# Reordering the emission of a state-space scan: stages cut into phases and interleaved

## The chip, the cores and the metric

The kernel runs on all 8 cores of one Trainium2 chip. Each core computes one of the eight sequences of the batch with the same program; no core talks to another. The metric is device time in microseconds (us) of the slowest core. The program is written with one instruction stream per engine and explicit semaphores.

## What is computed

The reference is one layer of a hybrid network on x of shape (8, 4096, 1024): a feed-forward block (`silu(a)*b`, inner width 2816), a mixer, a second feed-forward block, a final norm. The change touches only the chunked state-space scan of the mixer (24 heads of 64, 4 groups of 6 heads, state size 128):

```python
xd = xs * dt                                    # per head
scores = einsum('bclgn,bcmgn->bcglm', Cc, Bc)
M = scores * exp(segsum(a))                     # lower triangle
y_diag = einsum('bcgrlm,bcmgrp->bclgrp', M, xd)
states = einsum('bcmgn,bcmgrp->bcgrpn', Bc, xd * decay_states)
carry = carry * chunk_decay + states            # scan over the chunks
y_off = einsum('bclgn,bcgrpn->bclgrp', Cc, prev) * decay_out
y = (y_diag + y_off + d_skip * xs) * silu(z)    # then an rmsnorm per group
```

## The kernel before

A core walks its sequence in 8 tiles of 512 positions. For each tile the phases follow one another: norm and transposes, feed-forward 1, norm, mixer, norm, feed-forward 2, store. Weights stream through a ring of three 1 MB slots filled by SyncE's queue. In the mixer come the input projections with a convolution (L501 to L561), a small pooling branch (L570 to L589), then the scan, twelve groups of transposes (L697) and the output projection (L447, 128 matmuls of 512 columns).

The scan runs over 16 items of a tile, `items = (m, g)`: 4 chunks m of 128 positions, 4 groups g. Engines execute in the order in which `P.op` is called; a helper works out each semaphore wait from the buffers named in `reads` and `writes`. A PSUM bank is exclusive: who reads it counts as a writer, so two readers of a bank wait for each other. Double buffers are indexed by `ig = i % 2`.

The steps of an item, with the letters that the text uses (lines of the kernel before):

| letter | engine, line | what | letter | engine, line | what |
|---|---|---|---|---|---|
| R | VectorE L623 | rhsD = a * triangle, both inputs in SBUF | M | TensorE L643 | 6 matmuls MT, xd into bank 2 |
| U | TensorE L628, L629 | f32 matmuls of rhsD, banks 0 and 1 | N | TensorE L647 | C times state_bf, bank 3 |
| X | ScalarE L631 | exp of banks 0 and 1 | K | TensorE L650 | B times xdd, bank 7 |
| W | GpSimd L633 | MT = exp * smk, SBUF only | A | VectorE L654 | yt from bank 2 |
| T | TensorE L610, L612 | transposes into bank 4 + ig | B | VectorE L657 | t1 from bank 3 |
| D, E, F | VectorE L616, L618, L620 | xd, xdd, xsD from that bank | C | VectorE L660 | state += bank 7 |
| V | ScalarE L622 | btok from that bank | S | ScalarE L662 | state_bf |
| d | GpSimd L640 | state *= chunk decay, SBUF only | G, H | GpSimd L663, L665 | yt + t1, times silu(z), SBUF only |
| smk | VectorE L601 | once per chunk, masked scores | Q | ScalarE L668 to L675 | norm of the group |

`stage_a(i)` is T, D, E, F, V, R, U, X, W; `stage_b(i)` is d, M, N, K, A, B, C, S, G, H, Q. The order written is stage_a(0), stage_a(1), then for each i: stage_b(i), stage_a(i+2), with the smk of a new chunk (prep_s) ahead of the stage_a of its first item. So each engine's queue before, for one turn of the loop: VectorE A, B, C of i, then D, E, F, R of i+2; TensorE M, N, K of i, then T, U of i+2; GpSimd d, G, H of i, then W of i+2; ScalarE S, Q of i, then V, X of i+2.

Of the kernel before, what the change touches and what calls it, by code (L numbers as in the profile page):

```python
# [137 lines left out]
def build_program(ntiles=8, stage=3):  # L138
# [23 lines left out]
    with ExitStack() as st:  # L162
# [123 lines left out]
        def pb(b):  # L286
            return [b_bank[b]]
# [198 lines left out]
        def mixer(t):  # L486
# [115 lines left out]
                                                             in1=tri.unsqueeze(1).broadcast_to([128, 4, 128]), op=ALU.mult),  # L602
                     reads=pb(6) + [b_cst], writes=[b_smk[i2]])

            def stage_a(m, g, ig):
                i2 = m % 2
                hs = slice(g * 6, (g + 1) * 6)
                bk = 4 + ig
                pst = bank(bk).bitcast(BF16)
                P.op("pe", [(lambda e, q=q, m=m, g=g, pst=pst: e.transpose(out=pst[:, q * 128:(q + 1) * 128], in_=xsT(3 * g + q, m), identity=ident[:]))  # L610
                            for q in range(3)] +
                           [lambda e, m=m, g=g, pst=pst: e.transpose(out=pst[:, 384:512], in_=BTm(g, m), identity=ident[:])],  # L612
                     reads=b_gT[3 * g:3 * g + 3] + [b_gT[12 + g], b_ident], writes=pb(bk))
                px = pst[:, 0:384].rearrange("p (h d) -> p h d", h=6)
                bc6 = lambda ap: ap.unsqueeze(2).broadcast_to([128, 6, 64])
                P.op("dve", lambda e, m=m, hs=hs, ig=ig, px=px: e.tensor_tensor(out=xd[ig][:], in0=px, in1=bc6(h24(dtv, m)[:, hs]), op=ALU.mult),  # L616
                     reads=pb(bk) + [b_dtc], writes=[b_xd[ig]])
                P.op("dve", lambda e, m=m, hs=hs, ig=ig, px=px: e.tensor_tensor(out=xdd[ig][:], in0=px, in1=bc6(h24(dts, m)[:, hs]), op=ALU.mult),  # L618
                     reads=pb(bk) + [b_dtc], writes=[b_xdd[ig]])
                P.op("dve", lambda e, hs=hs, ig=ig, px=px: e.tensor_tensor(out=xsD[ig][:], in0=px, in1=bc6(dsk_bc[:, hs]), op=ALU.mult),  # L620
                     reads=pb(bk) + [b_small], writes=[b_xsD[ig]])
                P.op("act", lambda e, ig=ig, pst=pst: e.copy(out=btok[ig][:], in_=pst[:, 384:512]), reads=pb(bk), writes=[b_btok[ig]])  # L622
# [13 lines left out]

            def stage_b(m, g, ig):
                hs = slice(g * 6, (g + 1) * 6)
                stg = state[:, hs, :]
                P.op("pool", lambda e, stg=stg, m=m, hs=hs: e.tensor_tensor(  # L640
                    out=stg, in0=stg, in1=h24(cdec, m)[:, hs].unsqueeze(2).broadcast_to([128, 6, 64]), op=ALU.mult),
                    reads=[b_state[g], b_dtc], writes=[b_state[g]])
                P.op("pe", [(lambda e, r=r, ig=ig: e.matmul(bank(2)[:, r * 64:(r + 1) * 64], lhsT=MTt[ig][:, r, :], rhs=xd[ig][:, r, :],  # L643
                                                            start=True, stop=True)) for r in range(6)],
                     reads=[b_MT[ig], b_xd[ig]], writes=pb(2))
                sbf = state_bf[:, hs, :].rearrange("p h d -> p (h d)")
                P.op("pe", lambda e, g=g, m=m, sbf=sbf: e.matmul(bank(3, 384), lhsT=CTm(g, m), rhs=sbf, start=True, stop=True),  # L647
                     reads=b_gT[16:20] + [b_statebf[g]], writes=pb(3))
# [145 lines left out]
```

How the kernel before makes its waits and increments, by code:

```python
                def body(engine, stream=stream):  # L126
                    for waits, fns, inc in stream:
                        for k, v in waits:
                            engine.wait_ge(self._semh(k), v)
                        n = len(fns)
                        for i, f in enumerate(fns):
                            ins = f(engine)
                            if i == n - 1 and inc is not None:
                                ins.then_inc(self._semh(inc[0]), inc[1])
```

## Time and profile before

| | value |
|---|---|
| three runs, us | 5488.95, 5717.18, 5717.33; median 5717.18 |
| profiled execution, us | 5484.76 |
| its span on the slowest core (core 1), us | 5483.2 |
| spans of the eight cores, us | 5456.1 to 5483.2 |
| busy share: TensorE, VectorE, ScalarE, GpSimd | 62%, 28%, 25%, 20% |
| mean granted TensorE clock | 0.796 |
| scan loop of tile 3 (2575 to 2720): mean granted clock | 0.60 |
| start of one L640 to the next in that loop | 10.24 us, and 10.89 to 10.98 us in each fourth turn |

The busy shares are means over phases that follow one another, and say little of the scan: its phases have to be read from the timeline. The clock is given as a share of full speed. Its two levels seen here are 1.00 (2.4 GHz) and 0.50 (1.2 GHz); a window's value between them is a mixture.

### The profile page before, as it was taken

The page shows a single profiled execution, that of the slowest core. Times are in us where ns is not written, and L with a number is a line of the kernel's source. Part 1 is how long each engine was busy: PE and PEld are TensorE (multiplying, and loading weights), DVE is VectorE, ACT ScalarE, POOL GpSimd, SP SyncE. Part 2 cuts the span into 40 slices and gives each one's busy share as a digit, 9 for nine tenths or more (in the row PEclk, how much of TensorE's full clock was granted, in tenths as well). Part 3 has the DMA queues.
Part 4 walks back from the last instruction along what each step waited for, and adds up shares of the span by engine and source line. Part 5 has one row for each costly group of instructions (what it writes and reads, how often), then busy time and mean ns, then how long its engine had stood idle before and what let it go on. Part 6 is the DMA issues. An engine that isn't in the chain of part 4 may idle for free.

```text
span 5483.2 us, 48888 instructions; the slowest of 8 cores (5456.1 to 5483.2 us)
## 1 busy us (share of the span) xinstructions
PE 3419.8 (62%) x15572; PEld 1606.8 (29%) x15572; DVE 1513.5 (28%) x2380; ACT 1384.7 (25%) x2733; POOL 1089.6 (20%) x1085
## 2 busy tenths in 40 slices
PE   2470637675486746676476755877466764767557
PEld 0120323232242323233233322333233332323223
DVE  1100531124312432115311243114321153113431
ACT  0000531124212432115311242114221152113321
POOL 1101240013300242002400143002410033001430
PEclk7675869887698867898598876988688976988769
DMA  9999922331033201332033310232023310333103
GB/s 144 155 162 116 155 36 100 120 119 46 31 104 138 99 13 62 127 127 70 1 111 123 104 46 31 104 146 102 2 75 114 127 70 8 115 112 111 39 31 119
DMA packets 133135, 495.94 MB, mean 90 GB/s; under 512 B 11902, under 2 KB 64274, under 8 KB 88850
## 3 DMA queue, kind: packets, MB, share of 16 engines
q1 hardware_dynamic: 65730, 408.73, 21.5%
q0 software_dynamic: 67152, 84.07, 11.6%
q8 instruction: 130, 2.13, 0.2%
q14 instruction: 123, 1.01, 0.1%
HBM read 543.28 MB, written 65.06 MB: 111 GB/s over the span
## 4 chain that ended last, share of the span: by engine, by line
PE 48%; issue 16%; DVE 13%; DMA 11%; POOL 8%; ACT 3%; DVEq 0%; POOLq 0%; ACTq 0%; SPq 0%
PE PS L447 15%; PE PS L474 9%; PE PS L471 9%; DMA sb_ring<-scr_f_b 6%; DVE sb_scr L514 5%; PE PS L628 5%; POOL sb_xt L459 4%; PE PS L558 2%; PE PS L629 2%; POOL sb_state L640 2%; DVE sb_rhsD L623 2%; DMA sb_ring<-w_ada 2%; PE PS L501 2%; PE PS L425 1%; DMA sb_xt<-x 1%
## 5 line engine op out<-in xcount | busy, mean ns | idle before, releaser
L474 PE MATMUL PS<-sb_hT,sb_ring 128*128 128x512 bf16 x2816 | 690.4, 389 | 184.3 <-DMA sb_ring<-scr_f_b 183.5
L628 PE MATMUL PS<-sb_rhsD,sb_cst 128*128 128x512 f32 x256 | 259.5, 1117 | 752.5 <-DVE sb_rhsD L623 604.4
L459 POOL TENSOR_TENSOR sb_xt<-sb_xt,sb_scr 128x512 f32<-128x512 f32 x192 | 239.9, 1265 | 2456.1 <-DVE sb_scr L456 2442.1
L471 PE MATMUL PS<-sb_hT,sb_ring 128*128 128x512 bf16 x2816 | 693.8, 391 | 22.0 <-DVE sb_hT L435 11.4
L447 PE MATMUL PS<-sb_ring,sb_gT 128*128 128x512 bf16 x2816 | 620.6, 383 | 24.9 <-DVE sb_gT L480 17.2
L480 DVE TENSOR_TENSOR sb_gT<-sb_scr,PS 128x512 bf16<-128x512 f32 x352 | 242.2, 688 | 1251.0 <-PE PS L474 1202.4
L425 PE MATMUL PS<-sb_ident,sb_yn 128*128 128x128 bf16 x768 | 85.1, 310 | 706.8 <-DVE sb_yn L419 706.8
L478 ACT ACTIVATE sb_scr<-PS 128x512 f32<-128x512 f32 x352 | 210.2, 597 | 1173.1 <-PE PS L471 1172.9
L474 PEld LDWEIGHTS PS<-sb_hT,sb_ring 128*128 128x128 bf16 x2816 | 275.2, 100 | 552.7 <-issue 254.5
L456 DVE TENSOR_TENSOR sb_scr<-PS,sb_gate_bc 128x512 f32<-128x512 f32 x192 | 130.6, 691 | 1094.2 <-PE PS L447 868.8
L514 DVE SCALAR_TENSOR_TENSOR sb_scr<-sb_scr,sb_vecs 128x512 f32<-128x512 f32 x480 | 355.6, 762 | 162.8 <-ACT sb_scr L510 128.2
L471 PEld LDWEIGHTS PS<-sb_hT,sb_ring 128*128 128x128 bf16 x2816 | 281.4, 100 | 377.4 <-issue 68.9
L633 POOL TENSOR_TENSOR sb_MT<-sb_expD,sb_smk 128x768 bf16<-128x768 f32 x128 | 235.0, 1836 | 765.9 <-PE PS L650 385.5
L447 PEld LDWEIGHTS PS<-sb_ring,sb_gT 128*128 128x128 bf16 x2816 | 276.4, 99 | 369.1 <-issue 61.1
L412 ACT ACTIVATE sb_yn<-sb_xt 128x1024 bf16<-128x1024 f32 x96 | 101.4, 1056 | 968.1 <-POOL sb_xt L459 832.4
L501 PE MATMUL PS<-sb_hT,sb_ring 128*128 128x512 bf16 x1280 | 298.0, 393 | 10.7 <-ACT sb_scr L510 10.3
L628 PEld LDWEIGHTS PS<-sb_rhsD,sb_cst 128*128 128x128 f32 x256 | 63.1, 306 | 777.1 <-issue 777.1
L425 PEld LDWEIGHTS PS<-sb_ident,sb_yn 128*128 128x128 bf16 x768 | 79.7, 145 | 718.4 <-issue 718.4
L447 PE MATMUL PS<-sb_ring,sb_ymT 128*128 128x512 bf16 x1024 | 232.5, 391 | 6.1 <-DVE sb_ymT L705 5.2
L517 POOL COPY sb_halo<-sb_scr 128x3 f32<-128x3 f32 x160 | 105.6, 660 | 524.2 <-ACT sb_scr L510 524.2
L558 PE MATMUL PS<-sb_ring,sb_hT 128*128 128x512 bf16 x768 | 178.8, 389 | 38.2 <-ACT sb_sz L561 22.4
L654 DVE TENSOR_TENSOR sb_yt<-PS,sb_xsD 128x384 f32<-128x384 f32 x128 | 71.4, 557 | 428.2 <-PE PS L643 428.2
(131 smaller groups left out, 3703.7 us busy)
## 6 DMA issues: line engine op xcount, KB each, us to landing
sb_ring<-scr_f_a SPq DMA_DIRECT2D x80, 1024.0 KB, 6.6
sb_ring<-scr_f_b SPq DMA_DIRECT2D x80, 1024.0 KB, 4.9
sb_ring<-scr_f_o SPq DMA_DIRECT2D x80, 1024.0 KB, 5.4
sb_ring<-scr_m_o SPq DMA_DIRECT2D x32, 1024.0 KB, 4.8
sb_ring<-scr_m_xs SPq DMA_DIRECT2D x24, 1024.0 KB, 6.1
sb_ring<-scr_m_z SPq DMA_DIRECT2D x24, 1024.0 KB, 5.2
sb_ring<-w_ada POOLq DMA_DIRECT2D x18, 1024.0 KB, 20.0
sb_xt<-x POOLq DMA_DIRECT2D x32, 512.0 KB, 10.5
```

The costliest lines, as they stand in the source:

```text
L425: P.op("pe", [(lambda e, m=m, kc=kc, hb=hb: e.transpose(out=bank_bf(hb)[:, m * 128:(m + 1) * 128], in_=xn[:, m, kc * 128:(kc + 1) * 128], ...
L447: fns.append(lambda e, m=m, n=n, kk=kk, k=k, v=v: e.matmul(bank(m * 2 + n), lhsT=lhs[:, k, m * 128:(m + 1) * 128], rhs=v[:, kk, n * 512:(n ...
L459: P.op("pool", lambda e, m=m, n=n, tmp=tmp: e.tensor_tensor(out=xt[:, m, n * 512:(n + 1) * 512], in0=xt[:, m, n * 512:(n + 1) * 512], in1= ...
L471: P.op("pe", [(lambda e, kc=kc, va=va, jo=jo, ba=ba: e.matmul(bank(ba), lhsT=va[:, kc, jo * 128:(jo + 1) * 128], rhs=hT[:, kc, :], start=( ...
L474: P.op("pe", [(lambda e, kc=kc, vb=vb, jo=jo, bb_=bb_: e.matmul(bank(bb_), lhsT=vb[:, kc, jo * 128:(jo + 1) * 128], rhs=hT[:, kc, :], star ...
L478: P.op("act", lambda e, sa=sa, ba=ba: e.activation(out=sa[:, 0:512], in_=bank(ba), func=AF.Silu), reads=pb(ba), writes=[b_scr[2 + j % 2]])
L480: P.op("dve", lambda e, sa=sa, bb_=bb_, j=j: e.tensor_tensor(out=gT[:, j, :], in0=sa[:, 0:512], in1=bank(bb_), op=ALU.mult), reads=pb(bb_) ...
L501: P.op("pe", [(lambda e, kc=kc, v=v, q=q, bk=bk: e.matmul(bank(bk), lhsT=v[:, kc, q * 128:(q + 1) * 128], rhs=hT[:, kc, :], start=(kc == 0 ...
L514: P.op("dve", lambda e, raw=raw, acc=acc, cc=cc, k=k: e.scalar_tensor_tensor(out=acc[:, 0:512], in0=raw[:, k:k + 512], scalar=convw_fm[:, ...
L558: P.op("pe", [(lambda e, kc=kc, v=v, m=m, bk=bk: e.matmul(bank(bk), lhsT=hT[:, kc, m * 128:(m + 1) * 128], rhs=v[:, kc, :], start=(kc == 0 ...
L628: P.op("pe", [lambda e, rflat=rflat: e.matmul(bank(0), lhsT=ustr, rhs=rflat[:, 0:512], start=True, stop=True), lambda e, rflat=rflat: e.ma ...
L633: P.op("pool", lambda e, ig=ig, i2=i2, g=g: e.tensor_tensor(out=MTt[ig][:], in0=expD[ig][:], in1=smk[i2][:, g, :].unsqueeze(1).broadcast_t ...
```

## The change

The work of each item is the same, with the same instructions and buffers. `stage_a` is cut into a1 (R, U, X), a2_pe (T) and a2_rest (D, E, F, V, W); `stage_b` into state_decay (d), b_pe (M, N, K), b_dve (A, B, C, S) and b_tail (G, H, Q). They are called in this order:

```diff
-            for i in range(min(LOOK, len(items))):
-                emit_a(i)
-            for i, (m, g) in enumerate(items):
-                stage_b(m, g, i % 2)
-                if i + LOOK < len(items):
-                    emit_a(i + LOOK)
+            for i in range(2):
+                emit_a1(i)
+                a2_pe(*items[i], i % 2)
+                a2_rest(*items[i], i % 2)
+            state_decay(*items[0])
+            for i, (m, g) in enumerate(items):
+                ig = i % 2
+                if i + 2 < NI:
+                    emit_a1(i + 2)
+                b_pe(m, g, ig)
+                if i + 2 < NI:
+                    a2_pe(*items[i + 2], ig)
+                b_dve(m, g, ig)
+                if i + 1 < NI:
+                    state_decay(*items[i + 1])
+                b_tail(m, g, ig)
+                if i + 2 < NI:
+                    a2_rest(*items[i + 2], ig)
```

`emit_a1` calls prep_s (smk) for a new chunk and then a1. The queues after, for one turn: VectorE R of i+2, then A, B, C of i, then D, E, F of i+2; TensorE U of i+2, M, N, K of i, T of i+2; GpSimd d of i+1, G, H of i, W of i+2; ScalarE X of i+2, S, Q of i, V of i+2. No DMA is issued in the scan, and none is moved.

## Rows read from the trace of the kernel before

**Rows 1.** timeline: start us, us, engine line op; one loop cycle of tile 3.
```profile
2701.33 0.55 DVE L660 TENSOR_TENSOR sb_state<-sb_state,PS 128x384 f32<-128x384 f32 x1 [2.42 <-POOL sb_state L640]
...
2703.59 0.95 DVE L623 TENSOR_TENSOR sb_rhsD<-sb_dtc,sb_cst 128x768 f32<-128x768 f32 x1
...
2704.80 2.05 PE L628 MATMUL PS<-sb_rhsD,sb_cst 128*128 128x512 f32 x2 [5.95 <-DVE sb_rhsD L623]
...
2707.80 0.81 ACT L631 ACTIVATE sb_expD<-PS 128x768 f32<-128x768 f32 x1 [2.48 <-PE PS L629]
...
2708.13 0.56 DVE L654 TENSOR_TENSOR sb_yt<-PS,sb_xsD 128x384 f32<-128x384 f32 x1 [3.58 <-PE PS L643]
...
2708.60 0.55 DVE L657 TENSOR_TENSOR sb_t<-PS,sb_dtc 128x384 f32<-128x384 f32 x1
...
2708.81 1.80 POOL L633 TENSOR_TENSOR sb_MT<-sb_expD,sb_smk 128x768 bf16<-128x768 f32 x1 [5.65 <-PE PS L650]
2710.57 0.83 POOL L640 TENSOR_TENSOR sb_state<-sb_state,sb_dtc 128x384 f32<-128x384 f32 x1
2711.36 1.00 POOL L663 TENSOR_TENSOR sb_yt<-sb_yt,sb_t 128x384 f32<-128x384 f32 x1
2711.57 0.56 DVE L660 TENSOR_TENSOR sb_state<-sb_state,PS 128x384 f32<-128x384 f32 x1 [2.42 <-POOL sb_state L640]
...
2712.49 0.91 POOL L665 TENSOR_TENSOR sb_yt<-sb_yt,sb_sz 128x384 f32<-128x384 f32 x1
```

**Rows 2.** timeline: the last two items of tile 3.
```profile
2718.37 0.56 DVE L654 TENSOR_TENSOR sb_yt<-PS,sb_xsD 128x384 f32<-128x384 f32 x1 [3.58 <-PE PS L643]
...
2725.53 0.91 POOL L665 TENSOR_TENSOR sb_yt<-sb_yt,sb_sz 128x384 f32<-128x384 f32 x1
```

**Rows 3.** timeline: VectorE releases an idle GpSimd.
```profile
2555.01 0.69 DVE L574 SCALAR_TENSOR_TENSOR sb_pooledT<-sb_scr,sb_upool 128x512 bf16<-128x512 f32 x1 [5.26 <-POOL sb_scr L570]
2555.84 0.20 POOL L585 COPY sb_upool<-sb_upool 128x16 f32<-128x16 f32 x1 [0.93 <-DVE sb_pooledT L574]
```

**Rows 4.** timelines, cores 1, 7, 1: VectorE and GpSimd on SBUF together.
```profile
660.08 0.95 DVE L623 TENSOR_TENSOR sb_rhsD<-sb_dtc,sb_cst 128x768 f32<-128x768 f32 x1
660.13 2.55 POOL L633 TENSOR_TENSOR sb_MT<-sb_expD,sb_smk 128x768 bf16<-128x768 f32 x1 [9.47 <-ACT sb_expD L631]
...
1273.06 1.80 POOL L633 TENSOR_TENSOR sb_MT<-sb_expD,sb_smk 128x768 bf16<-128x768 f32 x1 [12.52 <-ACT sb_expD L631]
1273.14 2.53 DVE L623 TENSOR_TENSOR sb_rhsD<-sb_dtc,sb_cst 128x768 f32<-128x768 f32 x1
...
1208.54 0.76 DVE L514 SCALAR_TENSOR_TENSOR sb_scr<-sb_scr,sb_vecs 128x512 f32<-128x512 f32 x1 [10.67 <-ACT sb_scr L510]
1208.57 0.19 POOL L517 COPY sb_halo<-sb_scr 128x3 f32<-128x3 f32 x1 [21.08 <-ACT sb_scr L510]
```

**Rows 5.** timeline: the first items of tile 3.
```profile
2563.38 2.04 PE L628 MATMUL PS<-sb_rhsD,sb_cst 128*128 128x512 f32 x2 [3.49 <-DVE sb_rhsD L623]
...
2566.75 0.56 DVE L616 TENSOR_TENSOR sb_xd<-PS,sb_dtc 128x384 bf16<-128x384 bf16 x1 [3.63 <-PE PS L612]
...
2568.73 2.43 POOL L633 TENSOR_TENSOR sb_MT<-sb_expD,sb_smk 128x768 bf16<-128x768 f32 x1 [12.69 <-DVE sb_xsD L620]
...
2572.97 0.56 DVE L654 TENSOR_TENSOR sb_yt<-PS,sb_xsD 128x384 f32<-128x384 f32 x1 [3.48 <-PE PS L643]
```

**Rows 6.** windows: length, busy time (instructions) by engine, PEclk, DMA share, GB/s.
```profile
2560.00:2563.00 3.00, 0.00 (x0) 0.00 (x0) 2.79 (x5) 1.50 (x4) 0.00 (x0) 1.00 0.73 306
2563.00:2566.00 3.00, 2.62 (x4) 1.31 (x5) 0.12 (x1) 0.00 (x0) 0.00 (x0) 0.51 0.00 0
2705.00:2708.00 3.00, 3.00 (x11) 1.57 (x12) 0.00 (x0) 0.52 (x3) 0.00 (x0) 0.50 0.00 0
2733.00:2763.00 30.00, 29.50 (x128) 12.87 (x128) 0.33 (x1) 0.09 (x1) 0.00 (x0) 0.93 0.31 106
```

**Rows 7.** line 628: min/median/max ns of one matmul record.
```profile
L628 PE MATMUL PS<-sb_rhsD,sb_cst x256: 592/1061/1193, 654.9 to 5265.7; 128*128 128x512 f32 x128
```

More of the change, by code:

```diff
@@ L603, in prep_s, with a1 @@
                      reads=pb(6) + [b_cst], writes=[b_smk[i2]])
-            def stage_a(m, g, ig):
-                i2 = m % 2
+            bc6 = lambda ap: ap.unsqueeze(2).broadcast_to([128, 6, 64])
+            def a1(m, g, ig):
                 hs = slice(g * 6, (g + 1) * 6)
[L608 to L622, printed above, removed]
                 P.op("dve", lambda e, ig=ig, m=m, hs=hs: e.tensor_tensor(
@@ L632, in stage_a, with a2_pe, a2_rest @@
                      reads=pb(0) + pb(1), writes=[b_expD[ig]])
+            def a2_pe(m, g, ig):
+                bk = 4 + ig
+                pst = bank(bk).bitcast(BF16)
+                P.op("pe", [(lambda e, q=q, m=m, g=g, pst=pst: e.transpose(out=pst[:, q * 128:(q + 1) * 128], in_=xsT(3 * g + q, m), identity=ident[:]))
+                            for q in range(3)] +
+                           [lambda e, m=m, g=g, pst=pst: e.transpose(out=pst[:, 384:512], in_=BTm(g, m), identity=ident[:])],
+                     reads=b_gT[3 * g:3 * g + 3] + [b_gT[12 + g], b_ident], writes=pb(bk))
+            def a2_rest(m, g, ig):
+                i2 = m % 2
+                hs = slice(g * 6, (g + 1) * 6)
+                bk = 4 + ig
+                pst = bank(bk).bitcast(BF16)
+                px = pst[:, 0:384].rearrange("p (h d) -> p h d", h=6)
+                P.op("dve", lambda e, m=m, hs=hs, ig=ig, px=px: e.tensor_tensor(out=xd[ig][:], in0=px, in1=bc6(h24(dtv, m)[:, hs]), op=ALU.mult),
+                     reads=pb(bk) + [b_dtc], writes=[b_xd[ig]])
+                P.op("dve", lambda e, m=m, hs=hs, ig=ig, px=px: e.tensor_tensor(out=xdd[ig][:], in0=px, in1=bc6(h24(dts, m)[:, hs]), op=ALU.mult),
+                     reads=pb(bk) + [b_dtc], writes=[b_xdd[ig]])
+                P.op("dve", lambda e, hs=hs, ig=ig, px=px: e.tensor_tensor(out=xsD[ig][:], in0=px, in1=bc6(dsk_bc[:, hs]), op=ALU.mult),
+                     reads=pb(bk) + [b_small], writes=[b_xsD[ig]])
+                P.op("act", lambda e, ig=ig, pst=pst: e.copy(out=btok[ig][:], in_=pst[:, 384:512]), reads=pb(bk), writes=[b_btok[ig]])
                 P.op("pool", lambda e, ig=ig, i2=i2, g=g: e.tensor_tensor(
@@ L635, in stage_a, with state_decay @@
                     reads=[b_expD[ig], b_smk[i2]], writes=[b_MT[ig]])
-            def stage_b(m, g, ig):
+            def state_decay(m, g):
                 hs = slice(g * 6, (g + 1) * 6)
@@ L642, in stage_b, with b_pe @@
                     reads=[b_state[g], b_dtc], writes=[b_state[g]])
+            def b_pe(m, g, ig):
+                hs = slice(g * 6, (g + 1) * 6)
                 P.op("pe", [(lambda e, r=r, ig=ig: e.matmul(bank(2)[:, r * 64:(r + 1) * 64], lhsT=MTt[ig][:, r, :], rhs=xd[ig][:, r, :],
@@ L651, in stage_b, with b_dve @@
                      reads=[b_btok[ig], b_xdd[ig]], writes=pb(7))
+            def b_dve(m, g, ig):
+                hs = slice(g * 6, (g + 1) * 6)
+                stg = state[:, hs, :]
                 ytg = yt[:, hs, :]
-                ytgf = ytg.rearrange("p h d -> p (h d)")
                 P.op("dve", lambda e, ytg=ytg, ig=ig: e.tensor_tensor(out=ytg, in0=bank(2, 384).rearrange("p (h d) -> p h d", h=6),
@@ L662, in stage_b, with b_tail @@
                 P.op("act", lambda e, stg=stg, hs=hs: e.copy(out=state_bf[:, hs, :], in_=stg), reads=[b_state[g]], writes=[b_statebf[g]])
+            def b_tail(m, g, ig):
+                hs = slice(g * 6, (g + 1) * 6)
+                ytg = yt[:, hs, :]
+                ytgf = ytg.rearrange("p h d -> p (h d)")
                 P.op("pool", lambda e, ytg=ytg: e.tensor_tensor(out=ytg, in0=ytg, in1=t1[:], op=ALU.add),
@@ L678, in mixer, with emit_a1 @@
             items = [(m, g) for m in range(MT) for g in range(4)]
-            LOOK = 2
+            NI = len(items)
             done_s = set()
-            def emit_a(i):
+            def emit_a1(i):
                 m, g = items[i]
@@ L686, in emit_a @@
                     done_s.add(m)
-                stage_a(m, g, i % 2)
-            for i in range(min(LOOK, len(items))):
-                emit_a(i)
-            for i, (m, g) in enumerate(items):
-                stage_b(m, g, i % 2)
-                if i + LOOK < len(items):
-                    emit_a(i + LOOK)
+                a1(m, g, i % 2)
+            for i in range(2):
[3 more added lines that the diff above has]
+            state_decay(*items[0])
+            for i, (m, g) in enumerate(items):
+                ig = i % 2
[10 more added lines that the diff above has]
+                    a2_rest(*items[i + 2], ig)
             for cc in range(12):
```

## The prediction

> **What bounds the kernel now.** I read the busy shares first: no engine is full, because the phases of a tile follow one another. So only the scan's own stretch counts, and its limit must be a chain. In its timeline [rows 1] follow one cycle from a state addition C to the next: C starts at 2701.33, R at 2703.59 (2.26 later, with D, E, F between), U at 2704.80 (1.21), X at 2707.80 (3.00), W at 2708.81 (1.01), d at 2710.57 (1.76), the next C at 2711.57 (1.00). The sum is 10.24 us, the distance between turns, so this chain is closed and every engine on it waits for the others. The reader is to see the idle time in front of C, 2.42 us "<-POOL sb_state L640": the state addition waits for the decay d, which is queued on GpSimd behind W, and W belongs to a later item. Behind C in turn stand D to R of that later item's successor.
>
> The last two items have no stage a behind them. From A of item 14 (2718.37) to H of item 15 (2725.53) is 7.16 [rows 2]. From the first A (2572.97, [rows 5]) to that H the scan of tile 3 takes 152.56 us, and eight tiles do the same.
>
> **The change, part by part.** No instruction is added or taken away. The gain can only come from the loop's chain, and the start and end of each scan have to be priced too. R, U and so on are the letters of the step table.
>
> *d moved ahead.* It is now queued right behind W of the turn before and ahead of G. C no longer waits for it. I cost it at nothing: its 0.83 lies in the time in which GpSimd waits for B. If that cover were gone, C would again be late by up to d's length.
>
> *R and U moved ahead of b.* VectorE's order is now R, A, B, C, D, E, F, R. A needs M, and M is queued on TensorE behind U. From the rows: R to U 1.21, U to A 3.33 (2704.80 to 2708.13, where M also stood behind U), A to B 0.47, B to C and C to D also 0.47 (no wait is left there, so I take the same step), D to the next R 2.26 less 0.47, which is 1.79. The loop of VectorE and TensorE is 1.21 + 3.33 + 0.47 × 3 + 1.79 = 7.74 us [rows 1]. U's wait for X of the turn before ends long before. T is queued ahead of D's need: D starts 4.74 after U.
>
> *V behind Q.* V of i+2 and X of i+3 stand on ScalarE behind Q, which waits for H. In the rows H starts 4.36 after A (2712.49 less 2708.13) before; now it starts 2.29 after A, as the next part shows. Cost nothing: Q is finished before the next U is.
>
> *W behind H, and R beside W.* This is the part that decides. B starts 0.47 after A and lasts 0.55; an idle GpSimd starts 0.14 after the VectorE instruction that releases it (2555.01 + 0.69 to 2555.84, [rows 3]). So G starts 1.16 after A. G to H is 1.13 (2711.36 to 2712.49). H lasts 0.91, and instructions without a wait between them start about 0.04 before the end of the last one (W to d, 1.76 for 1.80). W thus starts 1.16 + 1.13 + 0.87 = 3.16 after A. The next R is due 3.20 after A. They collide in every turn, and both read two operands in SBUF. What that costs stands in [rows 4]: where W began 0.08 before R, W took its 1.80 and R took 2.53 instead of 0.95, and ended 0.81 after W (1275.67 and 1274.86); where R began 0.05 before W, R took its 0.95 and W 2.55. One waits for the other, whole. Who begins first wins, and the third pair shows the edge: a GpSimd copy that began 0.03 after a VectorE instruction took 0.19, without a wait. My W is 0.04 ahead of R, on GpSimd's side of that edge, so I let W win. Then R ends at 3.16 + 1.80 + 0.81 = 5.77 after A, U starts 0.26 after R's end (2703.59 + 0.95 to 2704.80), and the next A 3.33 later: a turn of 9.36 us, not 7.74. The turns with an smk cost no more, since smk lies in the time in which R waits.
>
> The Trainium skill has the rule for this (GPSIMD Engine Reference, section 1, Specifications): GpSimd shares its SBUF interfaces with VectorE, and contends with VectorE instructions that have two SBUF inputs. The trace agrees for R. A to F each read a PSUM bank, and in [rows 1] B (0.55) lies beside W (1.80), both at full speed. The page does not say who is served first; by it alone either order could be.
>
> *The start.* R0 takes the place of D0: U0 starts 1.79 earlier than 2563.38, at 2561.59. But T0 is now behind U0 on TensorE, so D0 starts 3.37 after U0 (2563.38 to 2566.75, [rows 5]) and R1 1.79 later, U1 1.21 later: 6.37 after U0. W0 is due 5.35 after U0 (2568.73), 0.19 after R1, and loses: no cost. W1 is due 4.01 after U1 (3.00 + 1.01) and R2 5.16 after U1, so W1 wins, and R2 ends 4.01 + 1.80 + 0.81 = 6.62 after U1. U2 follows 0.26 and A0 another 3.33 later: 10.21 after U1. A0 is at 2561.59 + 6.37 + 10.21 = 2578.17, which is 5.20 late. Against that stands the clock: the granted clock was still 1.00 in 2560 to 2563, after dense projections, and 0.51 in 2563 to 2566, where U0 runs now [rows 6]. With U0 1.79 earlier, 1.41 us of it lie at the high level. A record of U took 592 ns at least and 1061 in the middle [rows 7], so the high level halves it nearly, and I take 1.41 off. Bounds: 0 and 1.45. Start: 3.79 late.
>
> *The end.* Thirteen turns, not fourteen, carry an R. After A13, W15 runs from 3.16, d15 from 4.92, G14 from 5.71 (0.79 behind d), H14 from 6.84, G15 from 7.71, H15 from 8.84. Behind H15 nothing changes.
>
> *The sum.* A tile: 3.79 + 13 × 9.36 + 8.84 = 134.31 against 152.56, so 18.25 less, and 146.0 for eight. The profiled execution took 5484.76, which gives 5339 us, 2.7% less. That execution agrees with the lowest of the three runs shown; their median is 1.0424 times as long. A run that is longer by the same factor would show 5565. I keep the profiled scale for the forecast and let the range reach there. About 2% is what a measurement of this kernel can tell from no change.
>
> **The rivals.**
>
> *R wins.* My 0.04 is the difference of seven steps, each read to 0.01, and the R rows leave open everything between 0.08 before and 0.05 after. If R begins first, ten turns take 7.74, and the three with an smk, where R is 0.65 later, still 9.36. A tile takes 3.79 + 105.48 + 8.84 = 118.11, 34.45 less: 5209 us.
>
> *R is served only behind d.* When W ends, d is already queued (0.04 before the end), while R waits. No row shows a waiting VectorE instruction with GpSimd work back to back. If d goes first, each turn grows by 0.79 to 10.15, the start too: 145.37 a tile, 7.19 less, 5427 us, within 2%. For it: GpSimd's next instruction starts before the last has ended. Against it: the waiting side was served first where the roles were reversed, W behind R.
>
> *The clock rises in the loop.* TensorE ran U at 0.50 (2705 to 2708, [rows 6]), after an idle of 5.95. Its work is 4.29 a turn (10.24 less 5.95), so a turn of 9.36 leaves 5.07 idle: shorter, but still longer than the work. If all of U ran at the high level, 1.45 less a turn, 7.91, gives 5188 us. The rule of the Trainium skill is that the engine's default clock is 1.2 GHz and that activity brings it to 2.4 (TensorE: Matmul & The Clock Gate, Part 1); this trace shows both levels, and no U at the high level in the loop of tile 3.
>
> *Slower: the clock does not rise behind the scan.* The 128 matmuls of the output projection took 29.50 at 0.93 [rows 6]. If they stayed at 0.50 they would take 54.9, 25.4 more a tile, 203 in all, so 5542 us, 1% slower. It decides from 72% of that stage at the low level (18.25 of 25.4). Against it: the loop gets denser, and transposes still stand between.
>
> **How the numbers follow.** W wins and R comes next 0.50; R wins 0.22; R behind d 0.15; high clock in the loop 0.05; slower by the clock 0.04; 0.04 for a mixture or for a scan whose end is hidden. Leaving out both ends of the list, the range is 5200 to 5570: the low end just under R wins, the high end the longer runs of the likeliest case. Its own range on the profiled scale is 5325 to 5360, from the bounds of the start and 0.1 a turn. Faster by over 2% (under 5375 on the profiled scale): R wins, high clock and nearly all of the likeliest case, 0.71. Within 2%: 0.25. Slower: 0.04.
>
> **What the changed profile would show.** C with no wait for d. Turns near 9.36 with R about 2.6 long, beginning inside W, and no longer turn at a new chunk; R at 0.95 and W at 2.4 or more, with turns of 7.74 and three longer ones, if R wins; R over 3.3 if d goes first. The first A about 3.8 later behind smk. I am wrong if G starts later than 0.14 behind B, if GpSimd rather than R is late in the loop, or if the phases outside the scan change their length.

## The result and the profile after

| | before | after |
|---|---|---|
| median of all runs, us (number of runs) | 5650.44 (10) | 5370.12 (9) |
| lowest and highest run, us | 5477.76, 5862.61 | 5327.7, 5722.1 |
| profiled execution, us | 5484.76 | 5339.27 |
| its span on the slowest core, us | 5483.2 | 5337.7 |
| ratio of the times, 95% interval | | 0.9751 [0.9708, 0.9795] |

The change makes the kernel 2.5% faster. In some executions of either kernel the four cores of one die, or all eight, have a lower granted clock and the time is some per cent longer (5722.1 of the runs after is one); ratios and readings below leave those out, medians don't.

Steps keep their letters; the line numbers of the changed kernel are R L609, U L614/615, X L617, T L623/625, D, E, F L634/636/638, V L640, W L641, d L648, M, N, K L654/658/661, A, B, C L668/671/674, S L676, G, H L682/684, Q L687 to 694, smk L601. From the page of the changed kernel, its busy time and the groups of R and W (busy us, mean ns of one, idle time before):

```profile
PE 3385.7 (63%) x15322; PEld 1608.9 (30%) x15572; DVE 1656.6 (31%) x2380; ACT 1383.0 (26%) x2733; POOL 1167.6 (22%) x1085
...
L609 DVE TENSOR_TENSOR sb_rhsD<-sb_dtc,sb_cst 128x768 f32<-128x768 f32 x128 | 278.3, 2174 | 0.0
...
L641 POOL TENSOR_TENSOR sb_MT<-sb_expD,sb_smk 128x768 bf16<-128x768 f32 x128 | 236.7, 1849 | 84.0 <-DVE sb_xsD L638 65.0
```

R took 960 ns on the mean before (948 in the middle) and takes 2174 now, for the same shape. The extra 1214 ns are no work, and the page has them as busy time: VectorE's share rose from 28 to 31% while its work stayed the same. The idle time ahead of R is 0.0, since the profile books the wait inside the instruction. The timeline of core 4 shows one turn of tile 3:

```profile
2549.83 0.56 DVE L668 TENSOR_TENSOR sb_yt<-PS,sb_xsD 128x384 f32<-128x384 f32 x1 [3.58 <-PE PS L654]
...
2550.77 0.54 DVE L674 TENSOR_TENSOR sb_state<-sb_state,PS 128x384 f32<-128x384 f32 x1
2550.99 0.99 POOL L682 TENSOR_TENSOR sb_yt<-sb_yt,sb_t 128x384 f32<-128x384 f32 x1 [4.06 <-DVE sb_t L671]
...
2552.13 0.91 POOL L684 TENSOR_TENSOR sb_yt<-sb_yt,sb_sz 128x384 f32<-128x384 f32 x1
...
2553.00 1.80 POOL L641 TENSOR_TENSOR sb_MT<-sb_expD,sb_smk 128x768 bf16<-128x768 f32 x1
2553.02 2.60 DVE L609 TENSOR_TENSOR sb_rhsD<-sb_dtc,sb_cst 128x768 f32<-128x768 f32 x1
2554.76 1.54 POOL L648 TENSOR_TENSOR sb_state<-sb_state,sb_dtc 128x384 f32<-128x384 f32 x1
2555.87 2.04 PE L614 MATMUL PS<-sb_rhsD,sb_cst 128*128 128x512 f32 x2 [5.08 <-DVE sb_rhsD L609]
...
2559.20 0.56 DVE L668 TENSOR_TENSOR sb_yt<-PS,sb_xsD 128x384 f32<-128x384 f32 x1 [3.58 <-PE PS L654]
```

From A (L668) to A is 9.37 us; in [rows 1] a cycle was 10.24. C (L674) follows B with no wait; before it waited 2.42 for d. W starts 3.17 behind A, R 3.19, so W is ahead by 0.02. R ends at 2555.62, 0.82 behind W's end at 2554.80. d began at 2554.76 and took 1.54 instead of 0.83: it ended 0.68 behind R.

Means over the eight tiles of all eight cores, in us, from start to start:

| | before | after | predicted |
|---|---|---|---|
| smk of the first chunk to the first A | 13.3 | 16.7 | 3.79 more |
| first A to the last H | 152.9 | 130.6 | 130.5 |
| smk to the last H, sum of eight tiles | 1329.1 | 1178.3 | 146.0 less |

So the scans give back 150.8 us. The stretches between one scan and the next kept their length (465 to 479 us each, 471 and 470 on the mean). The start of tile 3 on core 4:

```profile
2504.21 0.69 DVE L601 TENSOR_TENSOR sb_smk<-PS,sb_cst 128x512 f32<-128x512 f32 x1 [2.43 <-PE PS L599]
...
2506.02 1.10 PE L614 MATMUL PS<-sb_rhsD,sb_cst 128*128 128x512 f32 x2 [1.92 <-DVE sb_rhsD L609]
...
2521.56 0.56 DVE L668 TENSOR_TENSOR sb_yt<-PS,sb_xsD 128x384 f32<-128x384 f32 x1 [3.58 <-PE PS L654]
```

The first U took 1.10 where [rows 5] have 2.04. Windows of the same core (length, busy time and instructions of TensorE, its weight loads, VectorE, ScalarE and GpSimd, granted clock, DMA share, GB/s) show why, then the loop, then the output projection behind it:

```profile
2504.00:2507.00 3.00, 1.08 (x5) 0.53 (x4) 1.56 (x2) 1.67 (x3) 0.00 (x0) 1.00 0.82 328
...
2521.00:2641.00 120.00, 52.45 (x218) 28.93 (x217) 72.89 (x94) 40.46 (x104) 67.02 (x52) 0.61 0.00 1
...
2660.00:2690.00 30.00, 27.75 (x128) 12.44 (x129) 1.59 (x4) 0.64 (x1) 0.25 (x1) 0.99 0.33 109
```

The first U runs at the high level (1.00, 2.4 GHz). The loop is at 0.61, as before (0.60). The projection is at 0.99, where [rows 6] have 0.93.

Two turns went the other way by themselves. One of them, core 4, tile 1, same columns as the timeline above:

```profile
1323.25 0.56 DVE L668 TENSOR_TENSOR sb_yt<-PS,sb_xsD 128x384 f32<-128x384 f32 x1 [3.58 <-PE PS L654]
...
1325.86 0.91 POOL L684 TENSOR_TENSOR sb_yt<-sb_yt,sb_sz 128x384 f32<-128x384 f32 x1 [0.45 <-POOL sb_yt L682]
1326.44 1.14 DVE L609 TENSOR_TENSOR sb_rhsD<-sb_dtc,sb_cst 128x768 f32<-128x768 f32 x1
1326.72 2.52 POOL L641 TENSOR_TENSOR sb_MT<-sb_expD,sb_smk 128x768 bf16<-128x768 f32 x1
...
1331.17 0.56 DVE L668 TENSOR_TENSOR sb_yt<-PS,sb_xsD 128x384 f32<-128x384 f32 x1 [3.59 <-PE PS L654]
```

H sat idle for 0.45 and began 2.61 behind A, not 2.30. W was thus 0.28 behind R, W took 2.52, and the turn 7.92. R took 1.14 and not 0.95: it ended 0.81 behind H, in whose time it began. On each of the eight cores 76 of the 128 R take 2.6, and the same two turns, in tiles 1 and 7, go this way (R 1.12 to 1.14, W 2.52 to 2.53, turn 7.89 to 7.92). So these two belong to their places in the program and are not chance. Why H is late there was not looked for.

### The profile page after: what moved, and what is told of

It reads as the page before. It is cut to its first block, busy times and chain, and to the rows that moved or that the text cites. A ratio compares the mean times of both kernels' runs of the same rounds, so it can differ in the third digit from the quotient of the medians.

```text
span 5337.7 us, 48542 instructions; the slowest of 8 cores (5293.6 to 5337.7 us)
## 1 busy us (share of the span) xinstructions
PE 3385.7 (63%) x15322; PEld 1608.9 (30%) x15572; DVE 1656.6 (31%) x2380; ACT 1383.0 (26%) x2733; POOL 1167.6 (22%) x1085
## 4 chain that ended last, share of the span: by engine, by line
PE 49%; DVE 17%; issue 14%; DMA 11%; POOL 5%; ACT 3%; DVEq 0%; POOLq 0%; ACTq 0%; another core or an unknown queue 0%; SPq 0%
PE PS L447 15%; PE PS L471 9%; PE PS L474 9%; DMA sb_ring<-scr_f_b 6%; DVE sb_scr L514 6%; DVE sb_rhsD L609 5%; PE PS L614 5%; POOL sb_xt L459 4%; PE PS L558 2%; PE PS L615 2%; DMA sb_ring<-w_ada 2%; PE PS L501 2%; PE PS L425 2%; DMA sb_xt<-x 1%; DVE sb_xdd L636 1%
## 5 line engine op out<-in xcount | busy, mean ns | idle before, releaser
L474 PE MATMUL PS<-sb_hT,sb_ring 128*128 128x512 bf16 x2752 | 681.5, 388 | 195.2 <-DMA sb_ring<-scr_f_b 191.8
L471 PE MATMUL PS<-sb_hT,sb_ring 128*128 128x512 bf16 x2752 | 687.7, 391 | 30.6 <-DVE sb_hT L435 17.3
L614 PE MATMUL PS<-sb_rhsD,sb_cst 128*128 128x512 f32 x256 | 251.7, 1085 | 598.5 <-DVE sb_rhsD L609 590.7
L456 DVE TENSOR_TENSOR sb_scr<-PS,sb_gate_bc 128x512 f32<-128x512 f32 x192 | 130.5, 690 | 1095.4 <-PE PS L447 866.9
L514 DVE SCALAR_TENSOR_TENSOR sb_scr<-sb_scr,sb_vecs 128x512 f32<-128x512 f32 x480 | 355.0, 761 | 168.6 <-ACT sb_scr L510 133.0
L501 PE MATMUL PS<-sb_hT,sb_ring 128*128 128x512 bf16 x1256 | 295.4, 394 | 11.9 <-ACT sb_scr L510 9.2
L609 DVE TENSOR_TENSOR sb_rhsD<-sb_dtc,sb_cst 128x768 f32<-128x768 f32 x128 | 278.3, 2174 | 0.0
L641 POOL TENSOR_TENSOR sb_MT<-sb_expD,sb_smk 128x768 bf16<-128x768 f32 x128 | 236.7, 1849 | 84.0 <-DVE sb_xsD L638 65.0
L614 PEld LDWEIGHTS PS<-sb_rhsD,sb_cst 128*128 128x128 f32 x256 | 61.2, 297 | 624.4 <-issue 624.4
L682 POOL TENSOR_TENSOR sb_yt<-sb_yt,sb_t 128x384 f32<-128x384 f32 x128 | 127.3, 994 | 445.7 <-DVE sb_t L671 445.7
L517 POOL COPY sb_halo<-sb_scr 128x3 f32<-128x3 f32 x160 | 102.8, 642 | 531.6 <-ACT sb_scr L510 531.6
```

Source lines behind the costliest of these rows:

```text
L471: P.op("pe", [(lambda e, kc=kc, va=va, jo=jo, ba=ba: e.matmul(bank(ba), lhsT=va[:, kc, jo * 128:(jo + 1) * 128], rhs=hT[:, kc, :], start=( ...
L474: P.op("pe", [(lambda e, kc=kc, vb=vb, jo=jo, bb_=bb_: e.matmul(bank(bb_), lhsT=vb[:, kc, jo * 128:(jo + 1) * 128], rhs=hT[:, kc, :], star ...
L501: P.op("pe", [(lambda e, kc=kc, v=v, q=q, bk=bk: e.matmul(bank(bk), lhsT=v[:, kc, q * 128:(q + 1) * 128], rhs=hT[:, kc, :], start=(kc == 0 ...
L514: P.op("dve", lambda e, raw=raw, acc=acc, cc=cc, k=k: e.scalar_tensor_tensor(out=acc[:, 0:512], in0=raw[:, k:k + 512], scalar=convw_fm[:, ...
L609: P.op("dve", lambda e, ig=ig, m=m, hs=hs: e.tensor_tensor(out=rhsD[ig][:], in0=h24(av, m)[:, hs].unsqueeze(2).broadcast_to([128, 6, 128]) ...
L641: P.op("pool", lambda e, ig=ig, i2=i2, g=g: e.tensor_tensor(out=MTt[ig][:], in0=expD[ig][:], in1=smk[i2][:, g, :].unsqueeze(1).broadcast_t ...
```

## The experiments

The theory to test: the loop of the changed kernel is R, U, A, and is 9.4 long only because W holds R back. Rival one: d's early place is what pays, and the rest of the new order adds nothing. Rival two: TensorE at the low clock is the floor, and R's wait costs little. Ratios are times over the kernel before, on the same chip.

**One part alone: the early decay.** The old order of stage a and stage b, with d by itself ahead:

```diff
+            state_decay(*items[0])
             for i, (m, g) in enumerate(items):
                 b_pe(m, g, ig); b_dve(m, g, ig)
+                if i + 1 < NI:
+                    state_decay(*items[i + 1])
                 b_tail(m, g, ig)
                 if i + 2 < NI:
                     old_a(i + 2)      # T, D, E, F, V, R, U, X, W
```

> The old order of stages (stage a whole behind stage b); only the decay d of item i+1 is emitted ahead of G of item i. My theory: with d off the path the loop is R, U, M, A to F, R as in the changed kernel, 7.74 us a turn, and because W now waits for X (8.42 after A) it lies beside A and B and not beside R. The start stays as before (first A 13.2 behind smk). Turns 7.8, with an smk 8.4, a scan 38 us shorter than before per tile: about 5180 us, ratio 0.947, faster than the change itself. Rival: the gain needs R and U ahead of b, and moving d alone gives the old 10.24 or at most the changed kernel's 9.37: ratio 0.975 or more.

Measured: 0.9613 [0.9589, 0.9637], turns of 8.38, and the first A 13.2 behind smk. This one edit gives 3.9%, more than the whole change, but not the 7.8 us that I expected. In the timeline of its core 5 W comes late:

```profile
2490.88 0.91 POOL L687 TENSOR_TENSOR sb_yt<-sb_yt,sb_sz 128x384 f32<-128x384 f32 x1
...
2491.98 1.06 PE L615 MATMUL PS<-sb_rhsD,sb_cst 128*128 128x256 f32 x2
...
2492.17 0.52 ACT L690 ACTIVATE sb_yn<-sb_yt 128x384 bf16<-128x384 f32 x1 [4.94 <-POOL sb_yt L687]
...
2493.46 0.62 ACT L697 ACTIVATE sb_yn<-sb_yt,sb_stat 128x384 bf16<-128x384 f32 x1
...
2494.13 0.81 ACT L617 ACTIVATE sb_expD<-PS 128x768 f32<-128x768 f32 x1
...
2495.21 1.80 POOL L644 TENSOR_TENSOR sb_MT<-sb_expD,sb_smk 128x768 bf16<-128x768 f32 x1 [3.41 <-DVE sb_state L677]
```

U's last matmul ended at 2493.04, and X (L617) could have run then. It began 1.09 later, because it stands in ScalarE's queue behind Q (L690 to 697) and V (L640), and Q had waited 4.94 for H (L687). The loop of this kernel is W, d, G, H, Q, V, X, W. That was a reading so far, and was put to its own test below.

The late W then meets R, which I had not expected here. The next turn, with A at 2501.41:

```profile
2503.59 1.80 POOL L644 TENSOR_TENSOR sb_MT<-sb_expD,sb_smk 128x768 bf16<-128x768 f32 x1 [3.08 <-ACT sb_expD L617]
2504.60 1.61 DVE L609 TENSOR_TENSOR sb_rhsD<-sb_dtc,sb_cst 128x768 f32<-128x768 f32 x1
2505.35 1.54 POOL L651 TENSOR_TENSOR sb_state<-sb_state,sb_dtc 128x384 f32<-128x384 f32 x1
```

W begins 2.18 behind A and R 3.19, so R waits 0.66 for W, and d waits for R. These 0.66 are the distance from 7.73 to 8.38. On cores 4 to 7, 242 of the 448 R of the loop take over 1.5.

**The other part alone: R and U ahead, d in its old place.**

```diff
-            state_decay(*items[0])
...
                 if i + 2 < NI:
                     emit_a1(i + 2)
+                state_decay(m, g)
                 b_pe(m, g, ig)
...
                 b_dve(m, g, ig)
-                if i + 1 < NI:
-                    state_decay(*items[i + 1])
```

> The changed kernel with d put back to its old place, directly ahead of b of its own item. GpSimd's queue is W, d, G, H in both cases, and W ends about 4.97 after A, long before the next C. My theory: no difference from the change, turns of 9.37, ratio 0.975. Rival: it is the early d that brought the gain, and the turns go back to 10.2: ratio 0.995.

Measured: 0.9776 [0.9753, 0.9798], turns of 9.37. The timeline of its core 7:

```profile
2546.58 1.81 POOL L641 TENSOR_TENSOR sb_MT<-sb_expD,sb_smk 128x768 bf16<-128x768 f32 x1
2546.60 2.60 DVE L609 TENSOR_TENSOR sb_rhsD<-sb_dtc,sb_cst 128x768 f32<-128x768 f32 x1
2548.34 1.55 POOL L648 TENSOR_TENSOR sb_state<-sb_state,sb_dtc 128x384 f32<-128x384 f32 x1
```

The loop is the same line for line, since d stands right behind W in either order. Once W is behind H, the two ways of calling d differ only at the ends of a scan: the last gap is 3.22 here and 2.63 in the changed kernel, and the first A comes 0.3 later (cores 4 to 7). Together that is 1.4 us a tile, 0.2%. In the changed kernel the early call of d is worth nearly nothing; nearly all its gain comes from the rest of the order, and part of what that could give is lost to R's wait.

**The suspected wait taken away: R reads the triangle from PSUM.** The triangle `tri` is written once a tile into spare columns of a PSUM bank by one matmul with the identity. R then has one operand in SBUF and one in PSUM; nothing is moved in the order.

```diff
+            P.op("pe", lambda e: e.matmul(bank(7)[:, 384:512], lhsT=identf, rhs=tri, start=True, stop=True),
+                 reads=[b_cst], writes=pb(7) + [b_tri])
...
-                    in1=tri.unsqueeze(1).broadcast_to([128, 6, 128]), op=ALU.mult),
+                    in1=bank(7)[:, 384:512].unsqueeze(1).broadcast_to([128, 6, 128]), op=ALU.mult),
```

> The changed kernel; R reads the triangle from 128 spare columns of a PSUM bank instead of SBUF, so it has one SBUF operand. Same numbers, same order. My theory (R waits for W because both want SBUF with two operands): R lasts 0.95 to 1.0 though W begins beside it, turns of 7.74, ratio 0.950. Rival (R is late for another reason, or any VectorE work beside W is slow): turns stay at 9.37, ratio 0.975.

Measured: 0.9469 [0.9416, 0.9522]. The timeline of its core 3:

```profile
2484.22 0.56 DVE L669 TENSOR_TENSOR sb_yt<-PS,sb_xsD 128x384 f32<-128x384 f32 x1 [3.56 <-PE PS L655]
...
2487.39 1.81 POOL L642 TENSOR_TENSOR sb_MT<-sb_expD,sb_smk 128x768 bf16<-128x768 f32 x1
2487.41 0.94 DVE L610 TENSOR_TENSOR sb_rhsD<-sb_dtc,PS 128x768 f32<-128x768 f32 x1
2489.16 0.84 POOL L649 TENSOR_TENSOR sb_state<-sb_state,sb_dtc 128x384 f32<-128x384 f32 x1
...
2491.94 0.56 DVE L669 TENSOR_TENSOR sb_yt<-PS,sb_xsD 128x384 f32<-128x384 f32 x1 [3.58 <-PE PS L655]
```

W is again ahead by 0.02, and the two now run side by side: R 0.94, W 1.81, d 0.84. The turn is 7.72, against 7.74 for a loop without the collision in the prediction (8.32 with an smk). R's wait is worth 2.8% of the kernel's time, as much as the change had brought. Rival two falls: a window of this loop (2484 to 2560) has a granted clock of 0.66, still near the low level, and the turn is shorter by 1.65, the whole of what R lost (2.60 less 0.94).

**The collision moved, not removed: W ahead of G and H.**

```diff
                 b_dve(m, g, ig)
                 ...                              # d of i+1, as before
+                if i + 2 < NI:
+                    a_w(*items[i + 2], ig)
                 b_tail(m, g, ig)                 # G, H, Q
                 if i + 2 < NI:
                     a2_rest(*items[i + 2], ig)   # D, E, F, V, and no longer W
```

> The changed kernel with W of item i+2 emitted ahead of G and H of item i on GpSimd. W then runs from about 0.7 to 2.5 after A, beside B to D, and R (3.19 after A) meets G, which ends at 3.43. My theory: R ends 0.81 after G, turns of 7.83, with an smk 8.9, ratio about 0.949. Rival (the wait is W's length wherever W stands, or the queue as a whole is the bound): turns stay above 9, ratio 0.975.

Measured: 0.9501 [0.9475, 0.9528], turns of 7.84 and 7.90, and 8.89 with an smk. The timeline of its core 1:

```profile
2484.95 1.81 POOL L644 TENSOR_TENSOR sb_MT<-sb_expD,sb_smk 128x768 bf16<-128x768 f32 x1 [2.71 <-PE PS L664]
...
2486.72 0.99 POOL L685 TENSOR_TENSOR sb_yt<-sb_yt,sb_t 128x384 f32<-128x384 f32 x1
2487.46 1.06 DVE L609 TENSOR_TENSOR sb_rhsD<-sb_dtc,sb_cst 128x768 f32<-128x768 f32 x1
2487.85 1.44 POOL L687 TENSOR_TENSOR sb_yt<-sb_yt,sb_sz 128x384 f32<-128x384 f32 x1
```

R now meets the end of G (0.99 long, to 2487.71) and takes 0.11 more than alone; H waits for R, and nothing in the loop waits for H.

**R made to win: R ahead of F.**

```diff
             def a2_rest(m, g, ig, nxt=None):
                 ...                            # D, E
+                if nxt is not None:
+                    emit_r(nxt)                # R of i+3
                 ...                            # F, V, W
             ...
                 if i + 2 < NI:
-                    emit_a1(i + 2)
+                    emit_u(i + 2)              # U, X
```

> The changed kernel with one swap on VectorE: R of item i+3 one place earlier, ahead of F of item i+2. R is then due 2.73 after A; H runs there on GpSimd from 2.30 to 3.20 (both operands in SBUF), W from 3.17. My theory (whichever two-operand SBUF work began first is let through, H as well as W): R waits for H only and ends 0.81 behind it, 4.01 after A, W waits for R; turns of 7.60, with an smk still 9.37; ratio about 0.949. Rival (only W shuts R out): turns of 7.27, ratio 0.944. Rival (the delay is no matter of who begins first): turns of 9 or more, ratio 0.97.

Measured: 0.9351 [0.9166, 0.9535] (0.949 expected, within it), turns of 7.61 as computed. The timeline of its core 0:

```profile
1851.46 0.91 POOL L688 TENSOR_TENSOR sb_yt<-sb_yt,sb_sz 128x384 f32<-128x384 f32 x1
1851.68 1.50 DVE L609 TENSOR_TENSOR sb_rhsD<-sb_dtc,sb_cst 128x768 f32<-128x768 f32 x1
1852.33 2.52 POOL L645 TENSOR_TENSOR sb_MT<-sb_expD,sb_smk 128x768 bf16<-128x768 f32 x1
```

R begins 2.53 behind A, not 2.73, and waits for the end of H (1852.37); W waits for R. So H shuts R out as W does. The turns with an smk were 7.66, where I had 9.37: smk delays R to 3.13 behind A, and W is due at 3.17, so R wins there as well. In one turn (tile 0, on seven of the eight cores) R came at 3.21 behind A, W was first at 3.17, and the turn was 9.37. Here 0.04 us decides over 1.7, as 0.02 does over 1.5 in the changed kernel. About a third of the turns without an smk were shorter than 7.45, with part of U at the high clock.

**R and U a further item ahead.** R of i+3 is called before M of i, and U and X of i+3 behind T of i+2; D to F and W stay where they are.

```diff
-                if i + 2 < NI:
-                    emit_a1(i + 2)
+                if i + 3 < NI:
+                    emit_r(i + 3)
                 b_pe(m, g, ig)
                 if i + 2 < NI:
                     a2_pe(*items[i + 2], ig)
+                if i + 3 < NI:
+                    emit_u(i + 3)
```

> The changed kernel with R, U and X one item further ahead (R of i+3 at the start of the turn, U and X of i+3 behind T of i+2), so that A no longer waits for an R of the same turn. The bounds left are the queues: VectorE 4.15 of work a turn, TensorE 4.29, GpSimd 4.55. My theory: R and GpSimd's four instructions exclude each other, so GpSimd's queue with R makes 5.5, and R behind W makes up to 5.8: turns of 5.5 to 5.8, ratio about 0.905. Rival (TensorE's or ScalarE's queue, or the chain through W, holds it): turns of 7 or more, ratio 0.945 or more.

Measured: 0.8981 [0.8805, 0.9157], turns of 5.71. A window inside its loop and a turn of its core 2 in tile 3, in which the order flips:

```profile
2385.00:2430.00 45.00, 26.96 (x141) 15.38 (x139) 43.33 (x58) 23.52 (x65) 40.36 (x32) 0.73 0.00 1
```

```profile
2433.43 1.81 POOL L643 TENSOR_TENSOR sb_MT<-sb_expD,sb_smk 128x768 bf16<-128x768 f32 x1
2434.64 1.42 DVE L609 TENSOR_TENSOR sb_rhsD<-sb_dtc,sb_cst 128x768 f32<-128x768 f32 x1
...
2438.57 0.91 POOL L686 TENSOR_TENSOR sb_yt<-sb_yt,sb_sz 128x384 f32<-128x384 f32 x1 [0.45 <-POOL sb_yt L684]
2439.16 1.14 DVE L609 TENSOR_TENSOR sb_rhsD<-sb_dtc,sb_cst 128x768 f32<-128x768 f32 x1
2439.44 2.54 POOL L643 TENSOR_TENSOR sb_MT<-sb_expD,sb_smk 128x768 bf16<-128x768 f32 x1
```

U no longer stands ahead of M, so A waits for neither. R had waited for part of W; at 2439.16 it came first, since H was late by the same 0.45 as in the changed kernel's tile 1, and the next turn was 4.24. The granted clock of this loop is 0.73, against 0.61 in the changed kernel's.

**Both together.** The order of the last kernel and the triangle in PSUM.

> As the kernel with U one item further, and R reads its triangle from the spare columns of PSUM bank 7 (K waits for R because of the bank). Without the shared SBUF access the bound is GpSimd's own 4.55 to 4.7, or TensorE's 4.29 and what K waits. My theory: turns of 4.7 to 5.0, ratio about 0.889. Rival (the shared access was not what held the kernel with U further): turns as there.

This run gave no interval; its lowest time was 4830.54, with spans of 4781 to 4829. The same program again:

> The same program as the kernel with U further and the triangle in PSUM, run again to get an interval. Its trace turned in 4.05 to 4.7. Theory: the spans seen (4781 to 4829 against 5456 to 5483 of before) are the whole gain, ratio 0.881. Rival (the single low time was luck): 0.89 or more.

Measured: 0.8805 [0.8722, 0.8888], median 4859.29. It is the fastest kernel of the study, 12% below before and 9.7% below the changed one (0.8805 over 0.9751). Timeline and window of its core 0:

```profile
2356.64 0.95 DVE L610 TENSOR_TENSOR sb_rhsD<-sb_dtc,PS 128x768 f32<-128x768 f32 x1
2357.51 0.55 DVE L671 TENSOR_TENSOR sb_yt<-PS,sb_xsD 128x384 f32<-128x384 f32 x1
...
2361.55 0.55 DVE L671 TENSOR_TENSOR sb_yt<-PS,sb_xsD 128x384 f32<-128x384 f32 x1
```

```profile
2336.00:2400.00 64.00, 35.57 (x234) 19.34 (x232) 56.08 (x102) 39.66 (x109) 60.43 (x55) 0.90 0.00 1
```

From A (L671) to A is 4.04, as in the turns near it. GpSimd falls behind meanwhile, with 4.57 from one W to the next, and late in the scan the turns of A are 4.3 to 4.7 too. GpSimd is busy 60.43 of 64 us, so W, d, G and H together (4.57 a turn) are the bound of this loop; its granted clock is 0.90. If that reading holds, little is left to gain by order alone; no run tests it.

**The queue that spoiled the decay-only kernel.** The decay-only kernel again, with Q of i called behind X of i+2:

```diff
                     a1(m2, g2, ig)        # R, U, X of i+2
+                b_q(m, g, ig)             # Q of i, no longer in b_tail
+                if i + 2 < NI:
+                    a_w(m2, g2, ig)       # W of i+2
```

> The kernel in which only d was moved turned in 8.38 and not 7.74. In its trace X stands on ScalarE behind Q and V, Q waits for H, and W waits for X. Here Q of item i is emitted behind X of item i+2, all else as there. My theory (that queue made the difference): X starts when U ends, W about 1.0 later, turns of 7.75, with an smk 8.4, ratio about 0.948. Rival (GpSimd and R alone make 8.38): no change, ratio 0.961.

This run gave no interval either; its lowest time was 5306.74, and in the profiled execution cores 4 to 7 had spans of 5172 to 5214. Its turns were 7.73. The same program again:

> The same program as the kernel with only d moved and Q emitted behind X, run again for an interval. Theory: its spans on the undisturbed die (5172 to 5214) hold, ratio 0.949. Rival (no gain over the kernel in which only d was moved): 0.961.

Measured: 0.950 [0.9426, 0.9574]. The timeline of its core 7:

```profile
2518.73 0.81 ACT L617 ACTIVATE sb_expD<-PS 128x768 f32<-128x768 f32 x1 [3.76 <-PE PS L615]
2519.44 0.52 ACT L694 ACTIVATE sb_yn<-sb_yt 128x384 bf16<-128x384 f32 x1
2519.74 1.81 POOL L644 TENSOR_TENSOR sb_MT<-sb_expD,sb_smk 128x768 bf16<-128x768 f32 x1 [2.36 <-PE PS L664]
```

X now waits for U alone ("<-PE PS L615") and Q follows it. W begins 0.68 behind A and has ended before R is due; the next R takes 0.95, and d 0.83 in every turn. The turn went from 8.38 to 7.73 (8.63 with an smk, not 8.4). So Q ahead of X was what cost the decay-only kernel its last 0.65 a turn, by way of a W that came late and met R, and that kernel, mended, gives 5.0%, twice the change.

The kernels side by side, with the commonest turn without an smk:

| kernel | turn, us | ratio |
|---|---|---|
| before | 10.24 | 1 |
| early decay alone | 8.38 | 0.9613 |
| early decay, Q behind X | 7.73 | 0.950 |
| the change | 9.37 | 0.9751 |
| the change, old decay | 9.37 | 0.9776 |
| the change, triangle in PSUM | 7.72 | 0.9469 |
| the change, W ahead of G | 7.84 | 0.9501 |
| R ahead of F | 7.61 | 0.9351 |
| R and U a further item ahead | 5.71 | 0.8981 |
| the same, triangle in PSUM | 4.05 to 4.5 | 0.8805 |

## Why the prediction was right or wrong

**What failed is the step "I keep the profiled scale for the forecast".** The forecast of 5339 stands against the 5484.76 of the profiled execution, which is a ratio of 0.9734; measured is 0.9751 [0.9708, 0.9795], so the ratio held. But the time shown beside it is a median of 5717.18, and against that the same 5339 reads as 6.6% less, where 2.5% was measured. At the measured ratio a time on the median's scale is 0.9751 × 5717.18 = 5575, 10 above the 5565 that the text gives for such a run, and 5 us outside the range. The three values shown (5488.95, 5717.18, 5717.33) already said that the median was not of the scale of the profile; a forecast to be read beside it had to be the ratio times the median. The median of all the runs after, 5370.12, is 0.6% above the forecast.

That the profiled execution took 5339.27 is in part luck: the mean span of the eight cores fell by 150.9, 5 us more than was summed, and only that of the slowest core by 145.5.

**The loop held.** The reading that C waits for d, and that this goes: right. W 3.16 and R 3.20 behind A: 3.17 and 3.19. R ends 0.81 behind W: 0.82. Turns of 9.36: 9.37. H 2.29 behind A: 2.30. The turns with an smk cost no more: 9.37 too. The three terms (start, turns, end) summed to 18.25 a tile; measured is 150.8 / 8 = 18.8.

**The start held too.** On the core and tile of its rows (core 1, tile 3) the first A came 3.67 later, against 3.79, and from the second U to that A it was 10.20, against 10.21. The first U ran at the high clock throughout (1.10 in the lines above). The mean over all tiles and cores is 3.4, mainly since tile 1 of the kernel before had a start 2 us longer than the others (15.1), which the prediction did not look at.

**d at nothing: right for the wrong reason.** d grew from 0.83 to 1.54 because it waits until R has ended, and still ended long before C. But the prediction gives the move of d as what frees C. In the old order it is (the decay-only kernel); in the new order the old call of d would have cost next to nothing, as the second experiment shows, since W itself now stands behind H of the turn before, and d behind W is done long before C.

**The rivals.** *R wins*: seen in two turns of each core, and built with R ahead of F; its turn is 7.9 and 7.61, near the priced 7.74. That W won was in part luck: it decides on 0.02 us, half of the 0.04 that was computed, and nothing in the trace of before could have told it surely; its chance of 0.22 stands. The edge that the third pair of [rows 4] was to show does not carry over: in the decay-only kernel a d that began 0.02 to 0.03 behind R waited for it (1.60 for 0.83). W won because it was first, not because it lay within an edge. *R behind d*: refuted. In all turns in which the two met R was served at W's end, ahead of d, which was already queued. *High clock in the loop*: not seen, 0.61, and no U from the fourth item on took less than 2.90 on any core. Part of the high level came where turns got shorter: 19% of the U took less than 2.8 with the triangle in PSUM, 37% with R ahead of F, 92% in the fastest kernel. *Slower, clock behind the scan*: not seen; the projection's window is at 0.99.

**Where the rest of the gain went.** The changed order would be worth 5.3% without the collision, and gives 2.5%. A smaller edit of the old order gives 5.0%.

The trace agrees with the rule of the Trainium skill (GPSIMD Engine Reference, section 1, Specifications) that GpSimd contends with VectorE instructions that have two SBUF inputs: R with one operand in PSUM ran beside W in 0.94, R with two took 2.60.

## What to carry to other kernels

When two engines can shut each other out, an order of instructions has to be checked for what meets in time, not only for what depends on what: here one multiplication that began 0.02 us too late cost half of the gain, and reading one operand from PSUM won it back. Before an order is refined, find the single wait that closes the loop and move only that; then see which queue the next wait stands in (here ScalarE, where the output's Q stood ahead of the next item's X). And forecast a ratio, and before it is turned into a time see whether the profiled execution and the median are of the same scale.

## What the runs showed of the hardware

- VectorE and GpSimd with two SBUF operands each: the second to begin waits for the whole first instruction, even when it is 0.02 us behind (R 2.60 for 0.95; W 2.52 for 1.80). The side that waits is served ahead of the other's next queued instruction (d 1.54 for 0.83, ended 0.68 behind R). The profile books all of this as busy time, so the idle column doesn't show it; a mean of 2174 ns beside 960 for the same shape does.
- Between R and GpSimd's W, d, G and H who begins first wins, down to 0.02 us. In the nine traces in which R has both operands in SBUF, GpSimd was 0.02 ahead in 1407 meetings and R always waited; R was 0.02 to 0.03 ahead in 54, and GpSimd always waited. At 0.01, the resolution of the times, either can be first.
- One operand is enough on GpSimd's side: in the kernel before, the copy L517 took 0.74 instead of 0.19 where it began 0.04 to 0.06 behind L514, which reads two on VectorE; 0.03 behind it did not wait.
- The same VectorE instruction with one operand in PSUM takes 0.94 beside W, and W 1.81: neither pays.
- A wait of GpSimd (H late by 0.3) flips who comes first, and in the kernel with R further ahead the next turn was 4.24 where those before took 5.71.
- The granted clock of the scan loop was higher in the shortest turns: 0.61 at 9.37, 0.62 to 0.67 in windows of the kernels with 7.6 to 8.4, 0.73 at 5.71, 0.90 at 4.04. The first U took 1.10 at 1.00, and 2.04 at 0.50. How much of the gain of the two shortest loops is the clock's was not measured by itself.
